# Hybrid attention and convolution block on eight cores: both K blocks first in eight PSUM banks, C and H in f32, one pass over x

## The diff under test

- K0 and K1 alternate unit by unit, in banks 0 to 3 and 4 to 7, ahead of everything else. The space of the turned x is given to weight units k tile by k tile as both K blocks have used it (`act` with 4 * n + 4).
- C and H use f32 in two 64-column halves, like Q. The two halo rows are a second set of matmuls with a 32-column operand (`halo_t`, 2 columns of x and 30 of zero), four k tiles in the four quarters of TensorE; ScalarE and VectorE add the four quarters.
- X is one pass over all eight heads (512 columns instead of 256), and V0 and V1 follow each X unit. x is read once less.
- The weight of the second norm is no longer loaded as a 64 x 2048 broadcast: it comes as columns and is applied when the rows are turned.
- Loads are issued in the order in which their places come free; ScalarE's and VectorE's work of the first part is written out in a fixed order.

```diff
-SPLIT = "KCHX"
-FIRST_PART = """
-K0.0 K0.1 Q0.0 Q0.1 Q0.2 K0.2 Q0.3 K0.3 Q1.0 Q1.1 K0.4 Q1.2 K0.5 Q1.3 C0.0 K0.6 C0.1 K0.7 C0.2
-K1.0 C0.3 K1.1 H0.0 H0.1 K1.2 H0.2 K1.3 H0.3 C1.0 K1.4 C1.1 K1.5 C1.2 C1.3 K1.6 H1.0 K1.7 H1.1 X0.0 H1.2 H1.3
-X0.1 B0.0 X0.2 B0.1 X0.3 B0.2 B0.3 V0.0 V0.1 B1.0 V0.2 V0.3 B1.1 B1.2 B1.3
-X1.0 X1.1 V1.0 X1.2 V1.1 X1.3 V1.2 V1.3
-"""
+FIRST_PART = " ".join(f"K{b}.{m}" for m in range(KT // 2) for b in range(2)) + """
+Q0.0 Q0.1 Q0.2 Q0.3 Q1.0 Q1.1 Q1.2 Q1.3
+C0.0 C0.1 C0.2 C0.3 H0.0 H0.1 H0.2 H0.3 C1.0 C1.1 C1.2 C1.3 H1.0 H1.1 H1.2 H1.3
+B0.0 B0.1 B0.2 B0.3 B1.0 B1.1 B1.2 B1.3
+X0.0 V0.0 V1.0 X0.1 V0.1 V1.1 X0.2 V0.2 V1.2 X0.3 V0.3 V1.3
+"""
...
+RING = 8
+RAW_PLACES = [("ring", n, 0, NEVER) for n in range(4, RING)]
+RAW_PLACES += [("keys", n, AFTER_START, UNIT_OF["Q0", 3]) for n in range(2)]
+RAW_PLACES += [("soft", 0, AFTER_START, LAST["Q1"] + 1)]
+RAW_PLACES += [("ring", 0, 2, NEVER), ("ring", 1, 4, NEVER)]
+RAW_PLACES += [("act", 4 * part + n, 4 * n + 4, NEVER) for n in range(4) for part in range(2)]
+RAW_PLACES += [("ring", n, K_END, NEVER) for n in (2, 3)]
+RAW_PLACES += [("rot", 1, LAST["X0"] + 1, NEVER), ("q", 0, UNIT_OF["O2", 0] + 1, NEVER)]
...
+LOADS = sorted(range(UNITS), key=lambda u: (SLOT_FREE[u], u))
...
+SCORE_AT = {("H0", 0, 1): 0, ("H0", 1, 1): 1, ("H0", 2, 1): 2, ("H0", 3, 1): 3,
+            ("C1", 0, 1): 4, ("C1", 1, 1): 5, ("C1", 2, 1): 6, ("C1", 3, 1): 7}
...
 def x_sums(name, m):
...
-                        pe.matmul(z_bank(k), hi, a_hi[half][:, t, :, :], start=t == 0, stop=False)
-                        pe.matmul(z_bank(k), hi, a_lo[:, t, heads, :], start=False, stop=False)
-                        ins = pe.matmul(z_bank(k), lo, a_hi[half][:, t, :, :], start=False, stop=t == ST - 1)
+                        pe.matmul(z_bank(k), hi, a_hi[:, t, :, :], start=t == 0, stop=False)
+                        pe.matmul(z_bank(k), hi, a_lo[:, t, :, :], start=False, stop=False)
+                        ins = pe.matmul(z_bank(k), lo, a_hi[:, t, :, :], start=False, stop=t == ST - 1)
...
 def conv_rows(name, m):
...
-                    ins = three(bank[0:CONV_ROWS, BANK[name], :], slice(0, CONV_ROWS), k, u, kk, k == 0, k == KT - 1)
+                    dst = bank[k % 2 * OWN:(k % 2 + 1) * OWN, BANK[name], :]
+                    pe.matmul(dst, own_t[:, k, :], w_raw[SLOT[u]][:, kk * NB:(kk + 1) * NB], start=k < 2, stop=k >= KT - 2)
+                for kk in range(UK):
+                    k = UK * m + kk
+                    dst = bank[kk * QUAD:(kk + 1) * QUAD, HALO_BANK[name], :]
+                    ins = pe.matmul(dst, halo_t[:, k, :], w_raw[SLOT[u]][:, kk * NB:(kk + 1) * NB], start=m == 0,
+                                    stop=m == KT // UK - 1)
```

More of the change, by code:

```diff
@@ L97 @@
 ORDER = {b: n for n, b in enumerate(BLOCKS)}
+K_END = LAST["K1"] + 1
 SIDE = (6, 7)
-SCORE_BANKS = (6, 5)
+SCORE_BANKS = (4, 5)
+COMBINE_BANK = 7
 X_BANKS = 4
-SINGLES = [b for b in sorted(FIRST, key=FIRST.get) if b[0] not in "KX"]
-BANK, BANK_BEFORE = {}, {}
+BANK = {"Q0": 0, "Q1": 1, "C0": 2, "H0": 0, "C1": 2, "H1": 0, "B0": 2, "B1": 3, "V0": 4, "V1": 5}
+HALO_BANK = {"C0": 3, "H0": 1, "C1": 3, "H1": 1}
+BANK_BEFORE = {"H0": "Q1", "C1": "C0", "H1": "H0", "B0": "C1", "B1": "C1", "X0": "B1"}
 _users = {}
[L108 to L118, removed]
@@ L121 @@
-STACKED = [b for b in BLOCKS if b[0] in "QBVOGUD"]
+for _b in sorted(FIRST, key=FIRST.get):
+    if _b[0] in "OGUD":
+        BANK[_b] = int(_b[1:]) if _b[0] == "O" else len(BANK) % 4
+        if BANK[_b] in _users:
+            BANK_BEFORE[_b] = _users[BANK[_b]]
+        _users[BANK[_b]] = _b
+STACKED = [b for b in BLOCKS]
 STACK_NO = {b: n for n, b in enumerate(STACKED)}
-RING, HI_RING = 5, 4
+HALO_NO = {b: n for n, b in enumerate(b for b in BLOCKS if b[0] in "CH")}
 NEVER = UNITS
-AFTER_START, AFTER_K0, BEFORE_K_T = 5, LAST["K0"] + 1, UNIT_OF["H0", 0]
@@ L129 @@
[L129 to L150, removed]
+RING = 8
+AFTER_START = 1
+RAW_PLACES = [("ring", n, 0, NEVER) for n in range(4, RING)]
@@ new lines @@
+RAW_PLACES += [("keys", n, AFTER_START, UNIT_OF["Q0", 3]) for n in range(2)]
[4 more added lines that the diff above has]
+RAW_PLACES += [("rot", 1, LAST["X0"] + 1, NEVER), ("q", 0, UNIT_OF["O2", 0] + 1, NEVER)]
+RAW_FULL = len(RAW_PLACES)
+RAW_PLACES += [("ring", n / 2, 0, 4) for n in range(4)]
@@ L151, in slots @@
+RAW_PLACES += [("rot", n / 2, AFTER_START, LAST["K0"] + 1 if n < 2 else K_END) for n in range(4)]
+HI_PLACES = [("rot", 1, UNIT_OF["C0", 3], NEVER), ("q", 0, LAST["C1"] + 1, NEVER)]
+HI_FULL = len(HI_PLACES)
+HI_PLACES += [("ring", 2 + n / 2, 0, K_END) for n in range(4)]
+def slots(places, full, units):
+    free, turns = [p[2] for p in places], [0] * len(places)
     slot, free_from, turn = [0] * UNITS, [0] * UNITS, [0] * UNITS
     for u in units:
-        n = min((n for n in range(len(free)) if u < until[n]), key=lambda n: free[n])
+        own, first = (range(full, len(places)), 0) if WHERE[u][0][0] == "K" else (range(full), AFTER_START)
+        n = min((n for n in own if u < places[n][3]), key=lambda n: (max(free[n], first), places[n][3]))
@@ L159, in slots @@
     return slot, free_from, turn
-SPLIT_UNITS = [u for u, (b, _m) in enumerate(WHERE) if b[0] in SPLIT]
+SPLIT_UNITS = [u for u, (b, _m) in enumerate(WHERE) if b[0] in "KX"]
 SPLIT_NO = {u: n for n, u in enumerate(SPLIT_UNITS)}
-SLOT, SLOT_FREE, SLOT_TURN = slots([p[2] for p in RAW_PLACES], [p[3] for p in RAW_PLACES], range(UNITS))
-HI_SLOT, HI_FREE, _ = slots([p[2] for p in HI_PLACES], [p[3] for p in HI_PLACES], SPLIT_UNITS)
+SLOT, SLOT_FREE, SLOT_TURN = slots(RAW_PLACES, RAW_FULL, range(UNITS))
@@ L200 @@
[L200 to L212, removed]
+Q_TURN_AT = ("C0", 3, 2)
@@ L238, in halo_keep, with build @@
     return keep
-def build(nc, x, attn_norm_w, columns, line_in, w_in, w_out, ffn_norm_w, w_gate, w_up, w_down, rope_cs, out):
+def build(nc, x, attn_norm_w, columns, line_in, w_in, w_out, w_gate, w_up, w_down, rope_cs, out):
     K = 1024
@@ L274, in build @@
     k_t = at("k_t", keys, [P, HEADS, SEQ])
-    rot = region(16 * K)
-    rot_a = at("rot_a", rot, [P, ST, NB])
-    rot_b = at("rot_b", rot + 8 * K, [P, 2, NB])
+    z_t = at("z_t", keys, [P, 2 * UK, HEADS, OWN])
+    hid_t = at("hid_t", keys, [P, FT, OWN])
+    rot = region(20 * K)
+    rot_a = at("rot_a", rot, [P, 2, ST, NB])
+    rot_b = at("rot_b", rot + 16 * K, [P, 2, NB])
+    a_hi = at("a_hi", rot, [P, ST, HEADS, OWN], F32R)
+    resid = at("resid", rot, [OWN, D])
     soft = region(14 * K)
@@ L310, in build, with home, size @@
     mixed_area = region(2 * K)
[L311 to L319, removed]
+    h_nat = at("h_nat", region(2 * K), [P, NB])
+    gated = [at("gated0", q_area, [P, NB]), at("gated1", mixed_area, [P, NB])]
+    halo_part = [at("halo_part0", bottom_area, [P, NB]), at("halo_part1", bottom_area + 2 * K, [P, NB]),
+                 at("halo_part2", mixed_area, [P, NB])]
+    areas = {"ring": ring, "rot": rot, "q": q_area, "act": act_a, "keys": keys, "soft": soft}
+    def home(place):
+        return areas[place[0]] + int(place[1] * 4 * UNIT)
+    def size(n, full):
+        return [P, UNIT if n < full else UNIT // 2]
+    w_raw = [at(f"w_raw{n}", home(p), size(n, RAW_FULL)) for n, p in enumerate(RAW_PLACES)]
+    w_lo = [at(f"w_lo{n}", home(p), size(n, RAW_FULL), F32R) for n, p in enumerate(RAW_PLACES)]
+    w_hi = [at(f"w_hi{n}", home(p), size(n, HI_FULL), F32R) for n, p in enumerate(HI_PLACES)]
     x_nat = at("x_nat", late, [P, ST, D])
@@ L409, in build @@
     s_bottom = sem("low_rows_copied")
+    s_top = sem("row_halves_added")
+    s_halo = sem("halo_parts_copied")
+    s_halo_sum = sem("halo_parts_added")
+    s_halo_zero = sem("halo_columns_zeroed")
     s_ident = sem("ident_steps")
@@ L490, in norm_col, with ffn_norm_cols @@
         return taps[:, TAPS + 1 + k:TAPS + 2 + k]
+    def ffn_norm_cols(b):
+        k = TAPS + 1 + KT + 4 * b
+        return taps[:, k:k + 4].unsqueeze(2).to_broadcast([P, 4, OWN])
     def rest_of(u):
@@ L511, in load @@
                     dst = dst.rearrange("p (t d) -> p t d", d=NB)
-                if RAW_PLACES[SLOT[u]][0] == "rot" and SLOT_TURN[u] == 1:
+                if RAW_PLACES[SLOT[u]][0] in ("rot", "keys", "soft") and SLOT_TURN[u] == 1:
                     sp.wait_ge(s_turned, 4 * ST)
                     sp.wait_ge(s_ssq, ST)
+                if RAW_PLACES[SLOT[u]][0] == "act" and SLOT_TURN[u] == 1:
+                    sp.wait_ge(s_own, 2)
                 sp.dma_start(dst, source(u)).then_inc(s_raw[SLOT[u]], 16)
@@ L527, in _ @@
             load(2)
+            load(3)
             sp.dma_start(cs[:, :, :, :], rope_cs).then_inc(s_cs, 16)
-            for u in range(3, UNITS):
-                load(u)
+            for u in LOADS:
+                if u > 3:
+                    load(u)
             for b in range(D // NB):
@@ L550, in _ @@
                                ALU.add).then_inc(s_own, 1)
+            pool.wait_ge(s_halo_zero, 1)
```

(195 more changed lines are left out.)

205 lines of the change are left out of this document (60 added, 145 removed).

## The program it belongs to

```python
xn = rms_norm(x, attn_norm_w)                       # x: 512 x 2048, f32
q, k, v, gate_b, gate_c, hc = split(xn @ w_in)      # each 1024 wide
q, k = rope(rms_norm(q, q_norm_w)), rope(rms_norm(k, k_norm_w))
for h in range(8):                                  # two 64-wide halves per head, mask by chunks of 64
    a = softmax(q1 @ k1.T) - lam * softmax(q2 @ k2.T)
    attn[h] = rms_norm(a @ v[h], subln_w) * (1 - lambda_init)
conv = gate_b * causal_conv3(gate_c * hc, conv_w)   # needs the 2 tokens before the core's own
h_res = x + concat(attn, conv) @ w_out
fn = rms_norm(h_res, ffn_norm_w)
out = h_res + (silu(fn @ w_gate) * (fn @ w_up)) @ w_down     # 5632 wide
```

## Baseline

| | |
|---|---|
| median of 3 runs | 745.74 us |
| profiled execution, its own time | 747.4 us |
| its span (slowest core; the cores 738.5 to 745.6 us) | 745.6 us |
| TensorE busy | 563.7 us (76%) |
| VectorE, ScalarE, GpSimd busy | 191.7, 159.6, 59.6 us |
| DMA | 220.46 MB, mean 296 GB/s |
| chain that ended last, by engine | DMA queue (SPq) 45%, TensorE 32%, DMA 15% |

### Its profile

The page is one execution under the profiler, slowest core; times in us unless marked ns, Lnnn a source line. Parts: engine busy times, 40 slices in busy tenths (PEclk is TensorE's granted clock), DMA queues, the critical chain, the costliest instruction groups (busy, mean ns, idle before and its releaser), DMA issues.

```text
span 745.6 us, 7678 instructions; the slowest of 8 cores (738.5 to 745.6 us)
## 1 busy us (share of the span) xinstructions
PE 563.7 (76%) x2815; PEld 287.0 (38%) x2815; DVE 191.7 (26%) x230; ACT 159.6 (21%) x214; POOL 59.6 (8%) x41
## 2 busy tenths in 40 slices
PE   6799999999899999866666666566666666666665
PEld 3556676577676697222222122112111221111111
DVE  3912786545762431230101010101010100000000
ACT  4712555333552342021100010101010100000000
POOL 0410352000330410000000000000000000000000
PEclk9999999999999999999999999999999999999999
DMA  8779756547699999999999999999999999999993
GB/s 222 258 215 283 224 145 198 165 141 219 210 318 347 316 336 333 310 340 344 340 345 323 343 343 345 341 332 339 342 340 338 340 335 341 340 338 340 333 337 128
DMA packets 34895, 220.46 MB, mean 296 GB/s; under 512 B 3584, under 2 KB 3626, under 8 KB 10155
## 3 DMA queue, kind: packets, MB, share of 16 engines
q1 hardware_dynamic: 34700, 218.94, 88.8%
q10 hardware_dynamic: 160, 1.05, 0.6%
HBM read 219.45 MB, written 0.52 MB: 295 GB/s over the span
## 4 chain that ended last, share of the span: by engine, by line
SPq 45%; PE 32%; DMA 15%; issue 3%; DVE 2%; ACT 2%; POOL 1%; DVEq 0%; ACTq 0%; POOLq 0%
SPq L516 45%; PE bank L1162 5%; PE bank L1164 5%; PE bank L1163 5%; DMA w_raw<-in_w_gate 5%; DMA w_raw<-in_w_up 5%; PE bank L1252 5%; DMA w_raw<-in_w_down 4%; PE bank L1195 2%; PE bank L1197 2%; PE bank L1196 2%; PE bank L1216 2%; PE bank L1299 1%; PE bank L1310 1%; PE bank L1398 1%
## 5 line engine op out<-in xcount | busy, mean ns | idle before, releaser
L1252 PE MATMUL bank<-w_raw,fn_t 128*64 128x512 f32 x704 | 170.5, 601 | 101.0 <-DMA w_raw<-in_w_up 53.2
L1252 PEld LDWEIGHTS bank<-w_raw,fn_t 128*64 128x64 f32 x704 | 50.4, 136 | 212.9 <-issue 212.9
L1252 PE MATMUL bank<-w_raw,hid_t 128*64 128x512 f32 x352 | 85.2, 601 | 50.0 <-DMA w_raw<-in_w_down 50.0
L641 ACT ACTIVATE bottom<-bank 64x512 f32<-64x512 f32 x36 | 21.4, 594 | 380.7 <-PE bank L1252 371.4
L823 DVE TENSOR_TENSOR w_lo<-w_raw,w_hi 128x2048 fp32r<-128x2048 f32 (+1 forms) x40 | 76.9, 1937 | 56.4 <-ACT w_hi L621 56.4
L1162 PE MATMUL bank<-w_hi,act_hi 128*128 128x512 f32 (+1 forms) x192 | 78.7, 410 | 7.0 <-DVE act_lo L837 3.7
L1164 PE MATMUL bank<-w_hi,act_lo 128*128 128x512 f32 (+1 forms) x192 | 75.5, 393 | 0.0
L1163 PE MATMUL bank<-w_lo,act_hi 128*128 128x512 f32 (+1 forms) x192 | 75.4, 393 | 0.0
L621 ACT ACTIVATE w_hi<-w_raw 128x2048 fp32r<-128x2048 f32 (+1 forms) x40 | 62.2, 1569 | 52.6 <-DMA w_raw<-in_w_in 49.1
L1252 PEld LDWEIGHTS bank<-w_raw,hid_t 128*64 128x64 f32 x352 | 25.2, 136 | 109.3 <-issue 109.3
L849 DVE TENSOR_TENSOR resid<-bank,resid 64x512 f32<-64x512 f32 x8 | 5.5, 683 | 150.2 <-PE bank L1252 150.2
(11 more groups left out here) (130 smaller groups left out, 425.7 us busy)
## 6 DMA issues: line engine op xcount, KB each, us to landing
w_raw<-in_w_gate SPq DMA_DIRECT2D x44, 1024.0 KB, 33.3
w_raw<-in_w_up SPq DMA_DIRECT2D x44, 1024.0 KB, 34.0
w_raw<-in_w_down SPq DMA_DIRECT2D x44, 1024.0 KB, 34.1
w_raw<-in_w_in SPq DMA_DIRECT2D x40, 1024.0 KB, 9.7
w_raw<-in_w_out SPq DMA_DIRECT2D x16, 1024.0 KB, 23.9
w_raw<-in_w_in SPq DMA_DIRECT2D x16, 512.0 KB, 5.5
w_raw<-in_x SPq DMA_DIRECT2D x8, 1024.0 KB, 7.9
x_nat<-in_x SPq DMA_DIRECT2D x4, 1024.0 KB, 14.1
```

The lines of the kernel that those rows point to most:

```text
L641: act.activation(bottom[:, n % 2, :], bank[OWN:P, BANK[name], :], ACT.Copy).then_inc(s_bottom, 1)
L1252: ins = pe.matmul(dst, operand[:, k, :], w_raw[SLOT[u]][:, kk * NB:(kk + 1) * NB], start=k < 2, stop=k >= last - 1)
```

## Measured

The edit saved 0.55% of the run time.

The changed kernel takes 742.73 us (median of 6 runs) against 747.21 us for the kernel before (6 runs); the ratio is 0.9945, 95% interval 0.9925 to 0.9966. It is faster by 0.55%, some 4 us. The prediction was 710 us.

What follows compares the result with a forecast made beforehand. The DMA queue bounds the kernel: time is the end of the first part plus the bytes still to come. 745.7 us less 7 (first part) less 28 (nine units ahead) gives 710 us, 8 in 10 within 695 to 731 us.

Steps and rivals of the forecast that it cites:

- The frame: Whole kernel: the DMA is full from 292 us on, so the end is the first part's end plus bytes still to come.
- The gain that was forecast behind the first part: Behind the first part: nine more units loaded ahead, at 3.1 us each (1.05 MB at 342 GB/s), save 28 us.
- the first part ends near 285 us, 7 us earlier: All work up to the last V matmul, with some 15 us of turns and bubbles: ends near 285 us, 7 us earlier.
- K was to end near 117 us: K, after the unchanged first 41 us: 336 matmuls at 0.218 us, some 75 us, with about 15 units waiting at its end.
- C and H, two projections of the convolution, were to cost 31 us: C and H in the first part: 31 us in halves, with the halo about 14 us more.
- The halo: Halo matmuls of C and H: about 14 us if four quarters of TensorE overlap.
- quarters of TensorE that do not overlap at 56 us: Strongest way to slower: 32-column halo tiles do not overlap, 64 times 0.88 us, 56 instead of 14 us; total 752 us.
- Q and B were put at 31 us: Q and B in the first part: 31 us, at 5.30 us for 24 instructions.
- 15 us had been allowed for these and the turns: First part: some 15 us for turns and bubbles, added to the matmul terms.
- The saved pass over x: X stretch: reading x once less brings no separate gain; it lies inside the 710 us sum.

## Afterwards

### Why the prediction was wrong

**The frame held.** It said that the time is the end of the first part (all up to the last matmul of V, the attention values) plus the bytes still to come then. With the loads for K (the keys) put ahead of the prefetch, the first part ended 9.5 us earlier than in the changed kernel, 142 MB were still to come in both, and the kernel took 12.6 us less by the ratios (6.2 us by the plain times, 736.54 for 742.73, on a chip on which the kernel before was 6 us slower). With the space of the turned x, which K reads, given up only behind K it was 8.7 us in the first part and 11.5 us in the time (4.5 by the plain times); with the K loads ahead and the attention scores moved as well, 13.8 and 13.5 us (7.3). These three and a kernel with only the scores moved were timed on one chip: they ended the first part 5.6 to 10.7 us before that one, and took 9.5 to 11.5 us less (ratios 0.9764 to 0.9791 for 0.9917, each known to some 0.5%). So a shorter first part does shorten the time; that it does so microsecond for microsecond fits these numbers but is not shown by them.

**The gain that was forecast behind the first part came, in part by luck.** Nine units more (1 MB of weights each) were to be ahead there and to shorten the rest by 28 us; it went from 453.7 to 428.3 us, by 25.4 us. The mechanism was right: with the loads held so that only six units of the output projection were ahead, the rest was 453 us again and the kernel as a whole 24 us slower than the changed one. The count was not: 149 MB were still to come before and 142 MB now, seven units less, which are 21 us. The other 4 us are a higher mean rate of the rest, 332 for 329 GB/s, which the forecast did not contain.

**The step that failed is the length of the first part: "the first part ends near 285 us, 7 us earlier".** It ends at 312.9 us, 21 us later than before and 28 us later than forecast. This is the main cause of the measured outcome: 21.0 us lost there and 25.4 us won behind it leave 4.4 us in the profiled spans, 0.55% in the times. That the kernel is faster at all, as forecast, is therefore no support for the sum. Two terms make up 19 of the 28 us:

- K was to end near 117 us, and ended at 128.3 us. The prediction counted the 15 units loaded ahead during K as free (15 it was), and did not ask what else stands in the same queue. A K load of 0.5 MB landed after 21.2 us behind about 6 MB of prefetch; TensorE idled 7.7 us and then ran 12 matmuls at half clock, which lost 2.4 us more. With the K loads ahead of the prefetch K ended at 118.0 us. That early prefetch was of no use anyway: with the turned x given up only behind K, the DMA fell to 27 GB/s at the end of K, filled the places while C and H were worked, and the kernel was 4.5 to 11.5 us faster.
- C and H, two projections of the convolution, were to cost 31 us in two halves of TensorE; these matmuls are busy for 42.6 us. In 8 of the 16 units the attention scores stand between the first and second k tile, so two matmuls that would share TensorE run one after the other, 1.0 us each: 6.53 us a unit. With the scores ahead of the pair a unit took 5.53 us. Yet the first part ended only 3.1 us earlier, since two heads then waited 1.6 us each for their softmax and the clock fell behind the first of these waits; 5 of these 8 us came back so.

The other terms are smaller. The halo, the two tokens before the core's own, took 17.9 us for a forecast of 14. So the way in which the kernel was to become slower, quarters of TensorE that do not overlap at 56 us, did not happen; eight halo instructions take 1.0 us. Q and B were put at 31 us, though the row named for it gives 28 (128 instructions at 5.30 us for 24); they are busy for 30.5 us. Waits behind K, 4.2 us for q's norm, 3.4 us for the gated rows, 2.0 us for B, come to about 11 us with smaller ones; 15 us had been allowed for these and the turns, which themselves take 7 us. No run tested them. With both large terms mended the last V matmul still started at 298.8 us, 14 us behind the forecast: what the runs leave open is how these 14 us are shared among the new softmax waits and the smaller terms.

**The saved pass over x is worth less than its bytes.** The prediction kept it inside the sum, and that was right. 4.2 MB take 12.3 us at 342 GB/s; with the second read put back the kernel was 4.6 us slower (ratio 1.0007 to the kernel before for 0.9945), since idle DMA time took up 3.0 of the 4.2 MB. TensorE gains little by the single pass too: 384 matmuls of 256 columns at 0.12 us before, 192 of 512 columns at 0.228 us now, 46 and 44 us.

So with the second read of x put back, the change equals the kernel before: the longer first part eats what the fuller places give. With the K loads put ahead it is 2.2% faster than the kernel before, both timed on one chip (ratio 0.9776), where the change as made is 0.55% faster.

### What to carry to other kernels

When prefetch and the loads that the next matmuls need share one queue, order the queue by when data is needed, not by when a place is free: a place given up early only helps if the DMA would otherwise be idle at the end. Where a DMA-bound stage follows, time two things: when the stage before ends, and how many bytes are ahead then. Here 8 MB less ahead cost their full transfer time, 24 us, and a stage before that ended 9 us earlier gave back some 5 to 13 us. Keep side work out from between two matmuls that share TensorE in halves, but look for the next limit before counting the gain: here 8 us were to come back and 3 did.

### What the runs showed that was not expected

Giving space up later made the kernel faster, by 4.5 us in the plain times and 11.5 us by the ratios. A matmul in 64-column halves took 1.0 us alone and 1.0 us beside its partner, so one stray instruction sequence in between cost 1.0 us. After 7.7 us of idle time TensorE ran at half clock for 5.4 us, 12 matmuls that lost 2.4 us; and in the kernel with the scores moved, matmuls of 1.1 us took 1.7 and 1.9 us behind an idle time of 1.6 us, 1.5 us lost, but kept their 1.1 us behind another one as long. A wait on TensorE can cost more than its own length.
